# Layer 1's down projection turned round: activations stationary, 512 weight columns moving, tokens on partitions

## The chip, the cores and the metric

The kernel runs on one core of a Trainium2 chip. The metric is device time in microseconds (us), lower is better. The program multiplies on TensorE (PE in the profile; its weight loads are listed apart, as PEld). ScalarE (ACT) and VectorE (DVE) split operands, evict PSUM and do the elementwise work, GpSimd (POOL) does some elementwise work and moves data, and SyncE (SP) issues the weight transfers.

## The reference

Two transformer layers over 256 context tokens and 256 latent tokens with 1024 channels. The end of a layer, which is what matters here:

```python
def conv_ffn(h, w_up, w_conv, w_down):
    u = dwconv3(h @ w_up, w_conv)
    return (u[..., :D_FF] * jax.nn.silu(u[..., D_FF:])) @ w_down      # D_FF = 2816

        f_l = conv_ffn(modulate(rmsnorm(xl, norm_ffn_pre[l]), mod_l[3], mod_l[4]), ffn_up[l], ffn_conv[l], ffn_down[l])
        xl = xl + mod_l[5] * rmsnorm(f_l, norm_ffn_post[l])
```

In the last layer only the 256 latent tokens are computed from the mixer on, and only `xl` is returned, as tokens x channels.

## The kernel before, in words

All activations lie with channels on the 128 partitions and tokens along the free axis: `X` is 8 tiles of 128 channels, each 512 tokens wide (context first, latent tokens from column 256). A projection computes one tile of 128 output channels: for each of its input tiles k the weights' 128x128 tile is the stationary operand and the tokens are the moving operand. In layer 0 that is 512 columns, in layer 1 from the gates on 256.

Products keep float32 accuracy with three matmuls in the type fp32r. Each operand is split in a high part (a copy rounded to fp32r, on ACT) and a low part (the rest, a subtraction on DVE), and hi x hi, hi x lo and lo x hi are added in PSUM: lines 2192, 2193 and 2194 in `project`. The activations' parts are `H2` for the up projection and `UA`/`UB` (the function `hidden`) for the down projection.

Weights come in blocks through `ring`, three slots of 128 x 2048 floats, by SP's queue (line 786). A slot is loaded again once DVE has made the low part of the last half of the old block. From `ring` the weights are split by halves (1024 columns, or 768 for the last of a down tile): ACT writes `whi` (line 1007), DVE `wlo` (line 1520). There are three buffers of each (`SPLIT = 3`), so a half can be split when PE is done with the half three before it; ACT waits for that on `mm_done` or `w_used`. The order of all three engines is fixed in the code: `job_list` numbers the PSUM jobs, one bank each in turn out of eight, and `split_until(n)` stands at chosen places among the other work of ACT and DVE.

The up projection of layer 1 is 44 jobs `("up", 1, j, g)` of 24 matmuls, j = 0 to 21, g = 0 and 1. For every j ACT scales the middle tap out of PSUM (line 1483), DVE adds the two neighbours (lines 2126 and 2128), ACT takes the silu of g = 1 (line 1488), POOL multiplies (line 961), ACT writes the product's high part (line 1470) and DVE the low part (line 2116, `product_lo`). PE does not wait for the last product until the down projection needs it.

The down projection is 8 jobs `("down", 1, j)`, one for each 128 output channels, of 22 x 3 matmuls with 256 columns moving. Each tile's weights are three blocks. ACT squares the result (line 978, `SQF`) and copies it (line 1497, `F`). DVE sums the squares of tiles 1 to 6 while PE goes on, and two matmuls with ones (`sum_squares`, line 2173) add the rest over the partitions, so that every partition holds each token's sum. ACT makes 1/sqrt of it with a logarithm and an exponential (`norm_root`, lines 984 and 987), DVE multiplies `F` by it and adds the gained result to `X` (`residual`, lines 1580 and 1586, eight tiles), and POOL stores each tile (line 964). The host transposes the result.

## Time and profile before

| | us |
|---|---|
| median of 3 runs | 1661.35 |
| lowest, highest | 1660.43, 1665.12 |
| span of the profiled execution | 1664.0 |
| PE, PEld busy in it | 1592.1, 1325.7 |
| DVE, ACT, POOL busy in it | 926.5, 792.8, 312.5 |

The profiled execution is one of its own; its span is what is given of its time, and it lies 2.65 us above the median. A matmul's duration in the trace includes its way through the array, so successive matmuls overlap, and what one costs is the distance between two starts. PE is therefore read by starts, and the other engines by durations and by what ended the idle time in front of them.

### The profile page before, as it was taken

The numbers are of one execution on the slowest core, as the hardware profiler recorded it, in microseconds if no ns is written. First come the engines' busy times: TensorE is split into PE (matmuls) and PEld (weight loads), VectorE is DVE, ScalarE is ACT, GpSimd is POOL, SyncE is SP. The second block draws the span as 40 slices with busy tenths as digits, with TensorE's granted clock in tenths as the row PEclk, the third lists the DMA queues.
The fourth block names the chain that finished last, engine by engine and source line by source line (L and its number), as shares of the span: only waits on it lengthen the run. The fifth ranks groups of instructions, "written<-read, shape, count | busy, mean of one in ns | idle before, by whom it ended". The sixth has DMA issues, their size and how long they took to land.

```text
span 1664.0 us, 33369 instructions
## 1 busy us (share of the span) xinstructions
PE 1592.1 (96%) x14226; PEld 1325.7 (80%) x14226; DVE 926.5 (56%) x1473; ACT 792.8 (48%) x1311; POOL 312.5 (19%) x256
## 2 busy tenths in 40 slices
PE   6999999999899999999999999999989899999997
PEld 3788767777678887888888885987876789899997
DVE  3273455565475568655553226645765366568754
ACT  4332456473354266444343225425764454566652
POOL 0160235413110000212222000402432220012201
PEclk9999999998999999999999999999997999999999
DMA  9752334223762352332226343933413295545463
GB/s 335 179 176 78 118 108 153 81 80 104 250 221 93 109 193 73 102 102 92 87 76 111 105 133 102 285 102 123 150 38 129 71 312 173 198 163 177 166 179 113
DMA packets 230738, 234.43 MB, mean 141 GB/s; under 512 B 6144, under 2 KB 217472, under 8 KB 230592
## 3 DMA queue, kind: packets, MB, share of 16 engines
q1 hardware_dynamic: 210720, 190.09, 35.2%
q0 software_dynamic: 15264, 35.92, 7.9%
q10 hardware_dynamic: 4608, 6.29, 1.1%
q8 instruction: 114, 1.87, 0.5%
q14 instruction: 32, 0.26, 0.0%
HBM read 216.55 MB, written 15.73 MB: 140 GB/s over the span
## 4 chain that ended last, share of the span: by engine, by line
PE 70%; DVE 3%; ACT 3%; issue 2%; DMA 1%; POOL 0%; ACTq 0%; DVEq 0%; POOLq 0%
PE ps L2192 17%; PE ps L2193 16%; PE ps L2194 16%; PE ps L2595 2%; PE ps L2241 2%; PE ps L2441 2%; PE ps L2429 1%; PE ps L2481 1%; PE ps L2403 1%; PE ps L2590 1%; PE ps L2588 1%; PE ps L2589 1%; PE ps L2217 1%; PE ps L2219 1%; PE ps L2218 1%
## 5 line engine op out<-in xcount | busy, mean ns | idle before, releaser
L1007 ACT ACTIVATE whi<-ring 128x1024 fp32r<-128x1024 f32 (+1 forms) x264 | 274.9, 1045 | 488.2 <-PE ps L2194 443.6
L1520 DVE TENSOR_TENSOR wlo<-ring,whi 128x1024 fp32r<-128x1024 f32 (+1 forms) x264 | 328.0, 1246 | 182.2 <-ACT whi L1007 181.5
L2192 PE MATMUL ps<-H,whi 128*128 128x256 f32 (+1 forms) x640 | 214.4, 335 | 1.8 <-DVE wlo L1520 1.8
L2193 PE MATMUL ps<-H,whi 128*128 128x256 f32 (+1 forms) x640 | 214.2, 335 | 0.0
L2194 PE MATMUL ps<-H,wlo 128*128 128x256 f32 (+1 forms) x640 | 214.2, 335 | 0.0
L2192 PE MATMUL ps<-HR,whi 128*128 128x512 f32 (+1 forms) x568 | 202.1, 356 | 0.5 <-DVE wlo L1520 0.3
L2194 PE MATMUL ps<-HR,wlo 128*128 128x512 f32 (+1 forms) x568 | 198.3, 349 | 0.0
L2193 PE MATMUL ps<-HR,whi 128*128 128x512 f32 (+1 forms) x568 | 198.2, 349 | 0.0
L2192 PEld LDWEIGHTS ps<-H,whi 128*128 128x128 f32 x640 | 121.5, 190 | 14.5 <-issue 2.3
L2193 PEld LDWEIGHTS ps<-H,whi 128*128 128x128 f32 x640 | 121.5, 190 | 12.3
L2194 PEld LDWEIGHTS ps<-H,wlo 128*128 128x128 f32 x640 | 121.5, 190 | 12.0
L2192 PEld LDWEIGHTS ps<-HR,whi 128*128 128x128 f32 x568 | 107.5, 189 | 18.1 <-issue 3.8
L2193 PEld LDWEIGHTS ps<-HR,whi 128*128 128x128 f32 x568 | 107.6, 189 | 14.0 <-issue 0.7
L2194 PEld LDWEIGHTS ps<-HR,wlo 128*128 128x128 f32 x568 | 107.5, 189 | 14.0
L899 POOL TENSOR_SCALAR pr<-pr,stat 128x512 f32<-128x512 f32 (+1 forms) x48 | 72.2, 1516 | 233.2 <-DVE stat L1792 233.2
L2192 PE MATMUL ps<-UA,whi 128*128 128x512 f32 (+1 forms) x320 | 107.6, 336 | 0.0
L2193 PE MATMUL ps<-UA,whi 128*128 128x512 f32 (+1 forms) x320 | 107.5, 336 | 0.0
L2194 PE MATMUL ps<-UA,wlo 128*128 128x512 f32 (+1 forms) x320 | 107.5, 336 | 0.0
L961 POOL TENSOR_TENSOR CU<-CU,rs 128x512 f32<-128x512 f32 (+1 forms) x22 | 39.4, 1789 | 289.0 <-ACT rs L1488 289.0
L2192 PE MATMUL ps<-HG,whi 128*128 128x512 f32 (+1 forms) x256 | 87.9, 343 | 0.9 <-DVE YB L1935 0.7
L2194 PE MATMUL ps<-HG,wlo 128*128 128x512 f32 (+1 forms) x256 | 86.0, 336 | 0.0
L2193 PE MATMUL ps<-HG,whi 128*128 128x512 f32 (+1 forms) x256 | 86.0, 336 | 0.0
(363 smaller groups left out, 3142.0 us busy)
## 6 DMA issues: line engine op xcount, KB each, us to landing
ring<-in_ffn_up SPq DMA_DIRECT2D x44, 1024.0 KB, 5.0
ring<-in_w_gate SPq DMA_DIRECT2D x32, 1024.0 KB, 6.6
ring<-in_ada_w SPq DMA_DIRECT2D x32, 1024.0 KB, 5.1
ring<-in_w_in SPq DMA_DIRECT2D x24, 1024.0 KB, 6.6
ring<-in_ffn_down SPq DMA_DIRECT2D x32, 512.0 KB, 3.7
ada<-in_ada_w SPq DMA_DIRECT2D x8, 1024.0 KB, 11.6
WB<-in_w_branch POOLq DMA_DIRECT2D x8, 1024.0 KB, 6.9
ring<-in_w_o SPq DMA_DIRECT2D x8, 1024.0 KB, 5.3
```

Source lines behind the costliest of these rows:

```text
L899: pool.tensor_scalar(pr[:, u % 4, 0:nk], pr[:, u % 4, 0:nk], stat[:, 2, u % 4:u % 4 + 1], None, ALU.mult).then_inc(p_ready, 1)
L961: pool.tensor_tensor(u, u, (rs, rt)[j % 2][:, c0:c1], ALU.mult).then_inc(u_ready, 1)
L1007: act.activation(whi[HALF_SLOT[m]][:, 0:kn, :], ring[:, SLOT[raw] % RING, 0:kn, P * half:P * half + P], ACT.Copy).then_inc(hi_done, 1)
L1520: dve.tensor_tensor(wlo[HALF_SLOT[m]][:, 0:kn, :], ring[:, SLOT[raw] % RING, 0:kn, P * half:P * half + P], whi[HALF_SLOT[m]][:, 0:kn, :].b ...
L2192: pe.matmul(o[:, c0:c1], hi[:, i, :], part(0, k), start=(k == 0), stop=False)
L2193: pe.matmul(o[:, c0:c1], hi[:, i, :], part(1, k), start=False, stop=False)
L2194: last = pe.matmul(o[:, c0:c1], lo[:, i, :], part(0, k), start=False, stop=(k == kn - 1))
L2217: pe.matmul(o, hi[:, k, :], part(0, k)[:, c0:c1], start=(k == 0), stop=False)
L2218: pe.matmul(o, hi[:, k, :], part(1, k)[:, c0:c1], start=False, stop=False)
L2241: last = pe.matmul(o[STRIP * g:STRIP * g + STRIP, 0:SLOT_N], cpad[:, k, :], w[:, k, :], start=(k < STRIPS), stop=(k >= KT - STRIPS))
L2441: last = pe.matmul(o[side(y), x, CH2 * b:CH2 * b + CH2].rearrange("k (g n) -> k g n", n=z), LM1[side(x), 2 * p + y, b, 0:CH], even_blocks( ...
L2595: last = pe.matmul(o[:, c0:c1], wb[:, 2 * i + k, P * (j % 2):P * (j % 2) + P], YB[:, 2 * i + k, c0:c1], start=(k == 0), stop=(k == 1))
```

## The change

Only the end of layer 1 changes. The hidden activations of 128 tokens become the stationary operand (two token blocks, b = 0 and 1), and 512 output channels of the weights move (two channel halves, h = 0 and 1). One PSUM bank holds 128 tokens x 512 channels, so there are four jobs `("out", h, b)` of 66 matmuls. The two token blocks are worked side by side in each half h, so that each split half of weights (two k tiles x 512 channels) serves 12 matmuls; for the last three halves of h = 1 (`LAST_PAIRS`) block 0 is finished first and then block 1.

With tokens on partitions the sum of squares lies along the free axis. ACT squares each job with an accumulated sum, and the norm is a [128 x 1] column; `sum_squares` of layer 1 goes. What has to be turned round for it is made during the up projection: four jobs `("xt", n)` behind up j = 3 to 6 transpose the latent half of `X`, which ACT writes over the context half, and two jobs `("row", n)` behind j = 8 and 9 spread the per-channel gain over all partitions by a product of ones with diagonal matrices that DVE makes at j = 0 to 7. The output is stored as tokens x channels by SP, in four pieces.

```diff
@@ job_list
         for j in range(FT):
             jobs += [("up", l, j, 0), ("up", l, j, 1)]
-        jobs += [("down", l, j) for j in range(8)]
-        jobs += [("ss", l, 3)] + FILL.get(("end", l, 0), [])
+            if l == LAYERS - 1:
+                jobs += [("xt", n) for n, at in enumerate(TURN_AT) if at == j]
+                jobs += [("row", n) for n, at in enumerate(ROW_AT) if at == j]
+        if l == LAYERS - 1:
+            jobs += [("out", h, b) for h in range(2) for b in range(2)]
+        else:
+            jobs += [("down", l, j) for j in range(8)]
+            jobs += [("ss", l, 3)] + FILL.get(("end", l, 0), [])
...
@@ SP
+                elif k == "out":
+                    k0, k1 = 4 * name[2], min(4 * name[2] + 4, FT)
+                    src = a["ffn_down"][LAYERS - 1, k0 * P:k1 * P, name[1] * WIDE:(name[1] + 1) * WIDE]
...
+            for b in range(2):
+                for h in range(2):
+                    sp.wait_ge(out_made, 2 * b + h + 1)
+                    sp.dma_start(out[P * b:P * b + P, WIDE * h:WIDE * h + WIDE], OM[:, b, h, :]).then_inc(stored, 16)
+            sp.wait_ge(stored, 16 * 4)
@@ POOL
-            for i in range(KT):
-                pool.wait_ge(x_ready, 24 + i + 1)
-                pool.dma_start(out[i * P:(i + 1) * P, :], X[:, i, CTX:T]).then_inc(stored, 16)
-            pool.wait_ge(stored, 16 * KT)
@@ ACT
+                    if l == LAYERS - 1 and j - 1 in TURN_AT:
+                        n = TURN_AT.index(j - 1)
+                        s = filled(act, ("xt", n)).rearrange("p (i t) -> p i t", i=2)
+                        act.activation(X[:, 2 * n:2 * n + 2, 0:CTX], s, ACT.Copy).then_inc(frees(("xt", n)), 1)
...
+                    def out_square(h, b):
+                        s = filled(act, ("out", h, b))
+                        if 2 * h + b:
+                            act.wait_ge(out_sq, 2 * h + b)
+                        act.activation(OSQ[:, :], s, ACT.Square, accum_out=stat[:, 0, 2 * b + h:2 * b + h + 1]).then_inc(out_sq, 1)
+
+                    first = first_down(l)
+                    split_until(first + K_PAIRS + SPLIT + 1)
+                    out_square(0, 0)
+                    out_square(0, 1)
+                    split_until(first + 2 * K_PAIRS)
+                    for b in range(2):
+                        out_square(1, b)
+                        act.wait_ge(out_bias, b + 1)
+                        act.wait_ge(out_sq, 3 + b)
+                        act.activation(stat[:, 1, 2 + b:3 + b], stat[:, 0, 2 * b + 1:2 * b + 2], ACT.Ln,
+                                       bias=stat[:, 1, b:b + 1], scale=1.0 / DM).then_inc(out_log, 1)
+                        act.wait_ge(out_log, b + 1)
+                        act.activation(stat[:, 2, b:b + 1], stat[:, 1, 2 + b:3 + b], ACT.Exp, scale=-0.5)\
+                           .then_inc(out_root, 1)
@@ DVE
+                    if l == LAYERS - 1 and j < KT:
+                        dve.tensor_scalar(DIAG[:, j, :], K("ident"), amod[:, 3, j, 1:2], None, ALU.mult).then_inc(diag_made, 1)
                 product_lo(FT - 1)
+                if l == LAYERS - 1:
+
+                    def out_scale(h, b):
+                        s = filled(dve, ("out", h, b))
+                        emptied(dve, ("row", h))
+                        dve.wait_ge(out_sq, 2 * h + b + 1)
+                        dve.tensor_tensor(OM[:, b, h, :], s, ROW[:, h, :], ALU.mult).then_inc(out_scaled, 1)
+
+                    first = first_down(l)
+                    split_until(first + K_PAIRS + SPLIT)
+                    for b in range(2):
+                        out_scale(0, b)
+                        dve.tensor_scalar(stat[:, 1, b:b + 1], stat[:, 0, 2 * b:2 * b + 1], 1.0 / DM, EPS,
+                                          ALU.mult, ALU.add).then_inc(out_bias, 1)
+                    split_until(first + 2 * K_PAIRS)
+                    for n in range(KT // 2):
+                        emptied(dve, ("xt", n))
+                    for b in range(2):
+                        out_scale(1, b)
+                        dve.wait_ge(out_scaled, 3 + b)
+                        dve.wait_ge(out_root, b + 1)
+                        for h in range(2):
+                            o = OM[:, b, h, :].rearrange("p (i n) -> p i n", n=P)
+                            x = X[:, 4 * h:4 * h + 4, P * b:P * b + P]
+                            dve.scalar_tensor_tensor(o, o, stat[:, 2, b:b + 1], x, ALU.mult, ALU.add).then_inc(out_made, 1)
+                    continue
@@ PE
+            def turn_x(j):
+
+                for n in [n for n, at in enumerate(TURN_AT) if at == j]:
+                    o = job(("xt", n))
+                    pe.wait_ge(x_ready, 24)
+                    for i in range(2):
+                        for b in range(2):
+                            last = pe.transpose(o[:, CTX * i + P * b:CTX * i + P * b + P],
+                                                X[:, 2 * n + i, CTX + P * b:CTX + P * b + P], K("ident"))
+                    done(last)
+                for n in [n for n, at in enumerate(ROW_AT) if at == j]:
+                    o = job(("row", n))
+                    for i in range(4):
+                        pe.wait_ge(diag_made, 4 * n + i + 1)
+                        last = pe.matmul(o[:, P * i:P * i + P], K("ones"), DIAG[:, 4 * n + i, :], start=True, stop=True)
+                    done(last)
+
+            def project_tokens(l):
+
+                for h in range(2):
+                    outs = [job(("out", h, b), b) for b in range(2)]
+                    tiles = []
+                    together = K_PAIRS - LAST_PAIRS * h
+                    order = [(n, x, b) for n in range(together) for x in range(2) for b in range(2)]
+                    order += [(n, x, b) for b in range(2) for n in range(together, K_PAIRS) for x in range(2)]
+                    for n, x, b in order:
+                        if n == len(tiles):
+                            m = half_no(("out", h, 1)) + n
+                            pe.wait_ge(lo_done, m + 1)
+                            tiles.append((whi[HALF_SLOT[m]], wlo[HALF_SLOT[m]]))
+                        k, (hi, lo) = 2 * n + x, tiles[n]
+                        if h == 0 and b == 0:
+                            pe.wait_ge(u_lo, FT * l + k + 1)
+                        u = [hidden(part, k)[:, CTX + P * b:CTX + P * b + P] for part in range(2)]
+                        pe.matmul(outs[b], u[0], wide(hi, x), start=(k == 0), stop=False)
+                        pe.matmul(outs[b], u[0], wide(lo, x), start=False, stop=False)
+                        last = pe.matmul(outs[b], u[1], wide(hi, x), start=False, stop=(k == FT - 1))
+                        if k == FT - 1:
+                            done(last)
+                        elif x and b:
+                            last.then_inc(w_used, 1)
```

How the engines' orders change is shown at three places. First PE at the end of the program, before: the last matmuls of tile 7, then the product of ones with the squares (`SQF`).

```order
L2194 MATMUL ps<-UB_70,wlo2_85 128x256
L2192 MATMUL ps<-UB_70,whi2_76 128x256
L2193 MATMUL ps<-UB_70,whi2_76 128x256
L2194 MATMUL ps<-UB_70,wlo2_85 128x256
L2173 MATMUL ps<-SQF_73,con 128x256 x2
L401 UNCONDITIONAL_BRANCH
```

In the projection to `out` now, the same operands in 512 columns; `UA_69` and `UB_70` are the stationary side here. Nothing of PE's follows the last of these jobs, so the product with `SQF` is gone.

```order
L2361 MATMUL ps<-whi2_76,UA_69 128x512
L2362 MATMUL ps<-wlo2_85,UA_69 128x512
L2363 MATMUL ps<-whi2_76,UA_69 128x512
L2361 MATMUL ps<-whi0_74,UB_70 128x512
L2362 MATMUL ps<-wlo0_83,UB_70 128x512
L2363 MATMUL ps<-whi0_74,UB_70 128x512
```

PE behind up j = 8 now: one of the six inserted jobs, between the last matmuls of that up job and the first of the next (`con` holds the ones).

```order
L2297 MATMUL ps<-H2_68,whi0_74 128x256
L2298 MATMUL ps<-H2_68,wlo0_83 128x256
L2341 MATMUL ps<-DIAG_93,con 128x128 x4
L2296 MATMUL ps<-H2_68,whi1_75 128x256
L2297 MATMUL ps<-H2_68,whi1_75 128x256
```

In front of it no break stood between up jobs. The four transposing jobs read `L2334 MATMUL ps<-con,X_49 128x128 x4` at such a place. Next DVE at the turn from the up to the down projection, before: the last low parts of the hidden activations (`UB`), then the low part of the third half of the down weights (`wlo2`).

```order
L2128 SCALAR_TENSOR_TENSOR rt<-ps,vec,rt 128x255
L2116 TENSOR_TENSOR UB_70<-CU_71,UB_70 128x256 x2
L1520 TENSOR_TENSOR wlo2_85<-ring,whi2_76 128x768
L1520 TENSOR_TENSOR wlo0_83<-ring,whi0_74 128x1024
L1520 TENSOR_TENSOR wlo1_84<-ring,whi1_75 128x1024
```

And now. The order is the same, and the third half is 1024 columns long.

```order
L2204 SCALAR_TENSOR_TENSOR rt<-ps,vec,rt 128x255
L2192 TENSOR_TENSOR UB_70<-CU_71,UB_70 128x256 x2
L1597 TENSOR_TENSOR wlo2_85<-ring,whi2_76 128x1024
L1597 TENSOR_TENSOR wlo0_83<-ring,whi0_74 128x1024
L1597 TENSOR_TENSOR wlo1_84<-ring,whi1_75 128x1024
```

Last, DVE in the middle and at the end of the down projection now. `OM` is the output tile, `stat` the [128 x 1] numbers.

```order
L1597 TENSOR_TENSOR wlo1_84<-ring,whi1_75 128x1024
L2217 TENSOR_TENSOR OM_95<-ps,ROW_94 128x512
L2223 TENSOR_SCALAR stat<-stat 128x1
L2217 TENSOR_TENSOR OM_95<-ps,ROW_94 128x512
L2223 TENSOR_SCALAR stat<-stat 128x1
L1597 TENSOR_TENSOR wlo2_85<-ring,whi2_76 128x1024
```

```order
L1597 TENSOR_TENSOR wlo0_83<-ring,whi0_74 128x1024
L2217 TENSOR_TENSOR OM_95<-ps,ROW_94 128x512
L2235 SCALAR_TENSOR_TENSOR OM_95<-OM_95,stat,X_49 128x512 x2
L2217 TENSOR_TENSOR OM_95<-ps,ROW_94 128x512
L2235 SCALAR_TENSOR_TENSOR OM_95<-OM_95,stat,X_49 128x512 x2
L418 UNCONDITIONAL_BRANCH
```

Where eight pairs of 256-wide instructions closed DVE's program, three 512-wide ones now stand behind the last PSUM job, and the two scalings of h = 0 stand before the low part of half 14.

## Rows read from the trace of the kernel before

**Rows 1.** The page, second part: the clock granted to PE, in 40 slices.

```profile
PEclk9999999998999999999999999999997999999999
```

**Rows 2.** Waits of PE from 1440 us on: total, times, longest.

```profile
PE ps L2192 <- DVE wlo L1520: 1.8, 1, 1.8
```

**Rows 3.** Timeline of PE: start us, us, engine line op; first down matmul.

```profile
1588.35 0.28 PE L2192 MATMUL ps<-UA,whi 128*128 128x256 f32 x1
```

**Rows 4.** Timeline of PE, the last down matmul and the sums.

```profile
1651.76 0.28 PE L2194 MATMUL ps<-UB,wlo 128*128 128x256 f32 x1
1651.88 1.33 PE L2173 MATMUL ps<-SQF,con 128*128 128x256 f32 x4
```

**Rows 5.** Timelines of ACT, DVE and POOL behind it.

```profile
1652.08 0.38 ACT L978 ACTIVATE SQF<-ps 128x256 f32<-128x256 f32 x1 [6.45 <-PE ps L2194]
1653.76 0.42 ACT L987 ACTIVATE rs<-rt 128x256 f32<-128x256 f32 x1
...
1654.30 0.76 DVE L1580 TENSOR_TENSOR F<-F,rs 128x256 f32<-128x256 f32 x2 [7.89 <-ACT rs L987]
...
1659.36 0.88 DVE L1586 SCALAR_TENSOR_TENSOR X<-F,amod,X 128x256 f32<-128x256 f32 x2
...
1660.79 0.54 POOL L964 DMA_DIRECT2D out<-X  x1
```

**Rows 6.** Timeline of PE in layer 0's down projection, 19 starts, first and last.

```profile
929.85 0.39 PE L2194 MATMUL ps<-UB,wlo 128*128 128x512 f32 x1
...
933.93 0.39 PE L2194 MATMUL ps<-UA,wlo 128*128 128x512 f32 x1
```

**Rows 7.** Timeline of PE around six float32 transposes (12 instructions).

```profile
1101.74 0.28 PE L2194 MATMUL ps<-HR,wlo 128*128 128x256 f32 x1
1101.87 1.47 PE L2319 MATMUL ps<-con,Z 128*128 128x128 f32 x12
1103.10 0.48 PE L2192 MATMUL ps<-HR,whi 128*128 128x512 f32 x1
1103.41 0.39 PE L2193 MATMUL ps<-HR,whi 128*128 128x512 f32 x1
```

**Rows 8.** Timelines of ACT and DVE at the turn to the down projection.

```profile
1586.31 1.06 ACT L1007 ACTIVATE whi<-ring 128x1024 fp32r<-128x1024 f32 x1 [0.53 <-DMA ring<-in_ffn_down]
...
1588.63 0.85 ACT L1007 ACTIVATE whi<-ring 128x768 fp32r<-128x768 f32 x1 [0.90 <-PE ps L2194]
1589.38 0.46 ACT L1483 ACTIVATE rt<-ps,vec 128x256 f32<-128x256 f32 x1
...
1592.61 1.28 ACT L1490 ACT_TABLE_LOAD   x1
...
1588.68 1.22 DVE L1520 TENSOR_TENSOR wlo<-ring,whi 128x1024 fp32r<-128x1024 f32 x1
1589.88 0.48 DVE L2126 SCALAR_TENSOR_TENSOR rt<-ps,vec,rt 128x255 f32<-128x255 f32 x1
...
1592.63 0.42 DVE L2116 TENSOR_TENSOR UB<-CU,UB 128x256 fp32r<-128x256 f32 x1 [1.42 <-ACT UB L1470]
1592.97 0.95 DVE L1520 TENSOR_TENSOR wlo<-ring,whi 128x768 fp32r<-128x768 f32 x1
```

**Rows 9.** Timeline of ACT: an activation of a bank with its accumulated sum.

```profile
1199.40 0.69 ACT L1224 ACTIVATE pr<-ps,stat 128x512 f32<-128x512 f32 x1
1199.97 0.21 ACT L1224 ACTIVATION_READ_ACCUMULATOR pr<-ps,stat 128x1 f32 x1
```

**Rows 10.** DVE groups by form: count, then busy us, mean ns, idle before.

```profile
L1994 DVE TENSOR_TENSOR GB<-GB,ps 128x512 f32<-128x512 f32 x16 | 11.0, 687 | 4.9 <-ACT GB L1372 4.6 <-PE ps L2590 0.2
...
L2128 DVE SCALAR_TENSOR_TENSOR CU<-ps,vec,CU 128x510 f32<-128x510 f32 x22 | 16.5, 749 | 0.8
```

**Rows 11.** DMA issues: KB each, median us from issue to landing.

```profile
gsave<-rt ACTq DMA_DIRECT2D x8, 256.0 KB, 2.5
...
out<-X POOLq DMA_DIRECT2D x8, 128.0 KB, 2.0
```

More of the change, by code:

```diff
@@ L332, in blocks_of @@
         return [(("down", l, job[2], q), 0) for q in range(3)]
+    if k == "out" and job[2] == 1:
+        return [(("out", job[1], n // 2), n % 2) for n in range(K_PAIRS)]
     return []
@@ L381, in half_no, with first_down @@
     return HALF[blocks_of(job)[0]]
+def first_down(l):
+    return half_no(("down", l, 0) if l < LAYERS - 1 else ("out", 0, 1))
 def fused_split(l, j):
```

62 lines of the change are left out of this document (50 added, 12 removed).

## The prediction

> **What bounds the kernel now.** I read the page's clock row first, then PE's waits, then timelines around the down projection of layer 1 and behind it. The granted clock is at its upper level, 2.4 GHz, in all but a few slices [rows 1], so no term below is a matter of the clock. From 1440 us on PE waits for a low part of weights once, 1.8 us, just behind the first three up jobs, and never again until the down projection is over [rows 2]: it starts a 256-wide matmul every 0.120 us. The first down matmul starts at 1588.35 [rows 3], the 528th and last at 1651.76 [rows 4]: 63.41 us for 527 steps, 0.1203 each, a stream without a hole. So in this stretch a microsecond on PE is a microsecond of the kernel. ACT and DVE have time to spare as sums, but not at each place, see below.
>
> Behind the last matmul stands a tail in which the engines work one after the other: the sums on PE to 1653.2, ACT, sixteen DVE operations from 1654.30 to 1660.24, and the last store, issued at 1660.79 [rows 4, 5]. From the end of PE's stream (1651.88) to the end of the span (1664.0) it takes 12.1 us; 3.2 of them lie behind the start of the last store's issue.
>
> **Part 1, the matmuls.** 8 x 22 x 3 = 528 of 256 columns become 4 x 22 x 3 = 264 of 512. The columns are the same in number, the instructions half. Layer 0's down projection has the same loads of 128 columns and the same operand kinds in 512 columns: 18 steps from 929.85 to 933.93, 0.2267 each [rows 6]. 264 x 0.2267 = 59.8 against 528 x 0.1201 = 63.4: **-3.5**. That the moving side is now weights and the stationary side activations changes no size, so I take this price; its bounds are -3.6 and 0, the latter if a 512-wide one cost two 256-wide ones.
>
> Both rows say that a matmul costs its columns at 2.4 GHz (106.7 and 213.3 ns) and 13.4 ns more. By the Trainium skill (TensorE: Matmul & The Clock Gate, "Wait — 56ns, not 53.3ns?") that fixed part is about 2.5 ns at the full clock, and half as many instructions would save 264 x 2.5 ns = 0.7 us in place of 3.5. The trace does not agree: 13.4 ns at both widths [rows 4, 6].
>
> **Part 2, the six inserted jobs.** Four jobs of four float32 transposes, and two of four float32 products of ones with a diagonal, 128 columns each. A float32 call is two instructions: six transposes show as 12, from 1101.87 to the next start at 1103.10, 0.103 each; the fp32r matmul behind them takes 0.31 to its successor instead of 0.23 [rows 7]. So a job is 8 x 0.103 + 0.08 + 0.01 = 0.92. The products with ones I take at the same price: the four instructions of the sums at the end, 256 columns each, take 1.33 with the last one's way through the array (about 0.4) [rows 4], some 0.23 per step, half of which is 0.115 for 128 columns. Six jobs make **+5.5**, and all of it lies on the path, since PE has no hole where they stand. Bounds: 4.9 (eight by 0.103 alone) and 6.6 (if each change of type cost 0.1 at both sides).
>
> Beside them ACT evicts six banks and DVE makes eight diagonals. ACT's eviction is of the kind of 0.69 us without the accumulated read [rows 9]; a 128x128 scaling on DVE is not in the trace and lies below a 0.48 us neighbour operation [rows 8]. Both get 0.92 us more of PE's time for each inserted job, and what they delay is a split that is ready some 3 us early. I count nothing. Without that cover each eviction would cost 0.6.
>
> **Part 3, the turn from up to down.** This is the place where splits are late. The third half of the down weights can be copied only when the last up matmul is over: hi at 1588.63, 0.85 us for 768 columns. Behind it in ACT's order is the scaling of the last up tile, at 1589.38; DVE's part of that tile follows the low part of the second half (1588.68 + 1.22 = 1589.90) at 1589.88 without idle time. The silu, POOL's product, its high part and its low part (1592.63) come next, and only then the third low part, 1592.97 + 0.95 = 1593.92 [rows 8]. PE needed it two halves after 1588.35, 5.76 later, at 1594.11: 0.2 us in time. Now the third half has 1024 columns. The high part takes 1.06 instead of 0.85, so the chain behind it moves by 0.21, and the low part takes 1.22 instead of 0.95: ready at 1594.4 on the old scale. PE needs it after two halves of 12 x 0.2267 = 2.72, at 1588.35 + 5.44 = 1593.79. **+0.7** with the signal. Bounds: 0, if the chain does not move, and 1.5, if the first wait is passed on to the fourth half. I do not expect the latter: ACT's table load, at 1592.61 for 1.28 [rows 8], moves by 0.21 too, the high part of half 3 ends by 1595.2 and its low part by 1596.5, and PE wants it 2.72 behind 1594.4, at 1597.1.
>
> After that a half has to be copied and subtracted in 5.44 us from the release of its buffer (1.06 + 1.22 + 0.1 = 2.4), a margin of 3 us. It narrows twice. In the middle ACT does half 14 (released 2.72 behind the turn to h = 1) and then two squares; DVE does two scalings between them and only then the low part of half 14: 2.72 + 1.1 + 0.8 + 0.8 + 0.8 + 1.3 = 7.5 against a need at 8.16. And the last half is released when block 0's separate stretch begins, ready 2.4 later, wanted after 12 matmuls, 2.72. Both pass, by 0.6 and 0.3; I count 0, and up to 0.5 in the range. Transfers are the same bytes in half as many issues, asked for earlier than before.
>
> **Part 4, the tail.** `sum_squares`, the sixteen DVE operations and POOL's eight issues go. What is now behind PE's stream, for block 1 alone: the last matmul leaves the array 0.39 behind its start, 0.16 behind the stream's end; ACT sees it 0.04 later. Square with accumulation 0.57 + 0.21 = 0.78 [rows 9], at 0.98. Then DVE's scaling from PSUM 0.69 [rows 10] to 1.71, beside ACT's logarithm and exponential of one column. These two are not in the trace: by the nearest row, the one-column read of 0.21 [rows 9], they end at 1.50; with the 0.42 of 256 columns [rows 5] each they would end at 1.9, 0.2 late. Then two 512-wide scale-and-adds of 0.75 [rows 10], the second started 0.66 after the first: 2.50 and 3.16. The store is issued at 3.20. The last store before took 3.2 from the start of its issue to the end of the span; a 256 KB store of ACT's queue takes 2.5 to landing where the 128 KB one took 2.0 [rows 11], so 3.2 to 3.7. End at 6.4 to 6.9, say 6.6: **-5.5**. Bounds: 6.0 (Square as short as 0.58 and everything else at its lowest) and 7.6 (every signal and small operation 0.1 more), so -6.1 to -4.5. Block 0 does not interfere: its last 18 matmuls are over 4.1 us ahead, and its own square, scaling and two additions take 3.
>
> The stores move from POOL's queue to SP's. By the Trainium skill (DMA: Bandwidth & Descriptors, "Specifications") the first byte comes after about 1 us from GpSimd's queue and about 0.6 from SP's or ACT's, which would make the tail 0.4 shorter. The rows do not bear it out: 2.0 from POOL, 2.5 from ACT with twice the bytes [rows 11].
>
> **Sum.** -3.5 + 5.5 + 0.7 - 5.5 = **-2.8**. The profiled span 1664.0 becomes 1661.2. The median of the runs is 2.65 below that span; every term is a distance on a path that is the same in any run, so I take the sum to the median: 1661.35 - 2.8 = **1658.5**. All bounds together give -4.8 to +4.1 (with the 0.5 for narrow places), 1656.5 to 1665.4. A difference under 0.3% (5 us) is about what a measurement of this kernel cannot tell from none.
>
> **Rivals.**
> A. *The inserted jobs are hidden.* If PE's step in the up projection were held by the splits and not by its own work, six jobs would fit in for nothing: -8.3, 1653. For it: every half passes two engines that have other work in between. Against it: PE has no idle time there, and the only wait is before up 3 [rows 2]. A weaker form, jobs at half price and a tail of 6.0, comes to -6.
> B. *Late halves, all along.* A half is now released by the last of 12 matmuls of both blocks; if hi and lo together take more than 5.44 us from the release, PE waits at every half. The first wait above is such a case (5.8 us). If the other 19 halves were late by the same 0.7, that is +13.3: 1671.8. Against it: outside the turn nothing stands between hi and lo, and 2.4 is far from 5.44. In the mild form only the middle and the last half are late by a microsecond each: +2, 1660.5, still no change.
> C. *The tail does not shrink*, because the 512-wide steps and the larger store take what the eight tiles took: +2.7, 1664. For it: fewer, larger steps overlap less. Against it: three DVE steps of 2.1 us in sum stand against 5.9.
> D. *A matmul's fixed part is small*, so that Part 1 gives 0.7 us: -2.8 + 2.8 = 0, 1661.4. In rows this needs 512 columns at 0.2375, where they show 0.2267.
>
> **How the numbers follow.** My forecast 0.70, A 0.12, B 0.07 (0.05 of it in the strong form), C 0.06, D 0.05. Faster by over 0.3% are A and the lower end of my own (0.13): 0.25. Slower are B's strong form and a part of C beyond its number: 0.08. The rest, 0.67, is within 0.3%. The range leaves out the strong forms of A and B: 1654 to 1664.5.
>
> **What would show it.** Steps of 0.227 in the new matmuls and about 60.5 us from first to last; one wait of PE for a low part, 0.7 us, at the third half, and no other; six breaks of 0.92 in the up stream, which from first to last is 5.5 longer; 6.6 us from the end of PE's stream to the end of the span. Wrong I would be most by a break of another price, by waits at more than one half, or by a store that lands late.

## The result, and the profile after

| kernel | median us | runs | lowest to highest |
|---|---|---|---|
| before | 1664.44 | 11 | 1658.30 to 1670.22 |
| changed | 1653.96 | 11 | 1649.19 to 1667.38 |

The ratio is 0.9948, with a 95% interval of 0.9925 to 0.9972: 8.6 us less, 4.7 to 12.5. The two medians lie 10.5 apart; 8.6 is what the ratio gives. The forecast was 2.8 us less and 1658.5 us, with a range of 1654.0 to 1664.5. The median of 1653.96 fell on the range's lower end, and the sign was right. The forecast started from 1661.35, the median of three runs, where eleven runs have 1664.44. Taken as differences, its range goes from 7.4 less to 3.2 more, and 8.6 less lies outside. Two later measurements of the same kernel gave 0.9967 and 0.9974 (below), so the 8.6 is the high one of three. They are 5.5 and 4.3 us and lie inside. The mean of the three, 0.9963, is 6.1 us.

The profiled spans are 1664.0 and 1652.2. These 11.8 us must not be read as the worth of the change. The program is the same up to layer 1's up projection, and yet its first up matmul starts at 1459.05 in the one trace and at 1452.04 in the other. So the span is cut at four places, and only the last three parts are compared:

| us | before | changed | difference | predicted |
|---|---|---|---|---|
| start to first up matmul (same work) | 1459.05 | 1452.04 | -7.0 | 0 |
| up: to the first down matmul | 129.30 | 132.89 | +3.6 | +5.5 |
| down: first to last matmul's start | 63.41 | 60.46 | -2.95 | -2.8 |
| tail: from there to the end of the span | 12.24 | 5.90 | -6.3 | -5.5 |

For the changed kernel 132.89 is the up part in another trace of it (the experiment "changed kernel again"). In the first trace it was 133.80, because 3.4 us passed at half the clock just behind the first three up jobs. The forecast counted the last two parts from the end of PE's stream; counted from the last start, as here, it is -2.9 and -5.4. Spans are given to 0.1 us, so the tails are no more exact than that. The sum of the changed parts is -5.7, against -2.8 predicted. So the jobs are cheaper by 1.9 and the tail is shorter by 0.8 than forecast, and the down stream is nearly as forecast.

The page of the changed kernel: busy time of each engine, then the clock granted to PE in 40 slices, which answers to [rows 1].

```profile
PE 1586.0 (96%) x13990; PEld 1312.6 (79%) x13990; DVE 926.5 (56%) x1467; ACT 792.9 (48%) x1309; POOL 309.4 (19%) x248
...
PEclk8999999999799999999999999999999999999999
```

The dip that [rows 1] have in their 31st slice is not there. The dips move from one execution to the next. A table by windows (us, then busy time and count of PE, PEld, DVE, ACT and POOL, then granted clock, DMA share, GB/s) shows one such place, in code that the change does not touch. Before:

```profile
1200.00:1300.00 100.00, 88.25 (x2145) 70.97 (x2145) 62.59 (x130) 56.31 (x105) 34.91 (x30) 0.91 0.24 77
```

Changed, the second row being the stretch at the start of the up projection:

```profile
1200.00:1300.00 100.00, 87.68 (x2362) 73.49 (x2363) 65.62 (x135) 60.82 (x114) 35.80 (x31) 1.00 0.25 82
1462.00:1467.00 5.00, 4.29 (x23) 4.32 (x24) 4.46 (x8) 2.66 (x4) 1.32 (x1) 0.66 0.63 205
```

The two kernels are some microseconds apart in the program here, but the clock tells enough: at 0.91 of the full clock up to 0.09 x 100 = 9 us of PE's work are lost, and PE got through 217 fewer matmuls. The second row has 0.66 in 5 us: with levels of 1 and 0.5 that is 3.4 us at half the clock. One stretch makes most of the 7.0 us. DVE runs the same operations in both programs up to here. One of them starts at 1253.50 before and at 1253.18 changed, and the 60th behind it at 1296.33 and 1289.87: 6.1 us arise in between, and the kernel before ran at half the clock from 1260 to 1277 (0.51 in that stretch, 1.00 in the changed kernel). Its own repeat below has 1.00 there and is 6.9 us ahead of it by 1296. Such stretches are scatter: over all the traces of this study the first up matmul starts between 1451.3 and 1466.9.

PE's waits from 1440 us on in the changed kernel, leaving out two of 0.4 us on other work (total us, times, longest), against [rows 2]:

```profile
PE ps L2296 <- DVE wlo L1597: 1.8, 1, 1.8
PE ps L2361 <- DVE wlo L1597: 0.5, 1, 0.5
```

The wait behind the first three up jobs is as before. One wait has come in, and it stands at the third half of the down projection. PE's timeline there (start us, us, engine, line, operation), the turn of [rows 3, 8]:

```profile
1591.08 0.39 PE L2363 MATMUL ps<-whi,UA 128*128 128x512 f32 x1
1591.95 0.50 PE L2361 MATMUL ps<-whi,UA 128*128 128x512 f32 x1 [0.49 <-DVE wlo L1597]
1592.29 0.39 PE L2362 MATMUL ps<-wlo,UA 128*128 128x512 f32 x1
```

From start to start that is 0.87 where a step is 0.23, and the step behind the wait is 0.34. The wait so costs 0.64 + 0.11 = 0.75 and not the 0.5 listed. DVE says why: the last hidden product's low part stands ahead of the third half's, as the prediction had it.

```profile
1590.34 0.43 DVE L2192 TENSOR_TENSOR UB<-CU,UB 128x256 fp32r<-128x256 f32 x1 [1.43 <-ACT UB L1516]
1590.68 1.22 DVE L1597 TENSOR_TENSOR wlo<-ring,whi 128x1024 fp32r<-128x1024 f32 x1
```

Behind it the stream has no hole: 1585.84 to 1646.30 is 60.46 for 263 steps, and 0.64 of it is the wait itself. That leaves 0.2274 a step (0.2270 without the slow step behind the wait), where [rows 6] gave 0.2267.

Now the inserted jobs, in PE's timeline of the changed kernel. The first is a job of transposes, the second one of products with ones.

```profile
1478.54 0.28 PE L2298 MATMUL ps<-H,wlo 128*128 128x256 f32 x1
1478.66 0.60 PE L2334 MATMUL ps<-con,X 128*128 128x128 f32 x4
1479.02 0.36 PE L2296 MATMUL ps<-H,whi 128*128 128x256 f32 x1
1479.22 0.28 PE L2297 MATMUL ps<-H,whi 128*128 128x256 f32 x1
...
1509.08 0.28 PE L2298 MATMUL ps<-H,wlo 128*128 128x256 f32 x1
1509.20 1.05 PE L2341 MATMUL ps<-DIAG,con 128*128 128x128 f32 x8
1510.01 0.36 PE L2296 MATMUL ps<-H,whi 128*128 128x256 f32 x1
1510.21 0.28 PE L2297 MATMUL ps<-H,whi 128*128 128x256 f32 x1
```

Both jobs hold four calls. The products are eight instructions, the transposes four. From the job's start to the second successor, less that successor's usual 0.12, the first costs 1479.22 - 1478.66 - 0.12 = 0.44 us and the second 1510.21 - 1509.20 - 0.12 = 0.89. The successor itself takes 0.20 instead of 0.12, which is the 0.08 of [rows 7]. That it comes from the change of type is not shown: the kernel before has the same 0.20 behind a short halt without one (below), and the wait above is followed by a slow step too. The six jobs cost 4 x 0.44 + 2 x 0.89 = 3.5 us. The measured +3.6 is close to it, but short halts add to one side and to the other; the experiment with the jobs alone sorts them out.

The tail, on ACT, DVE and SP, against [rows 4, 5]:

```profile
1646.30 0.39 PE L2363 MATMUL ps<-whi,UB 128*128 128x512 f32 x1
...
1646.72 0.60 ACT L1551 ACTIVATE OSQ<-ps 128x512 f32<-128x512 f32 x1 [2.77 <-PE ps L2363]
1647.21 0.19 ACT L1551 ACTIVATION_READ_ACCUMULATOR OSQ<-ps 128x1 f32 x1
1647.50 0.29 ACT L1562 ACTIVATE stat<-stat 128x1 f32<-128x1 f32 x1
1647.83 0.20 ACT L1565 ACTIVATE stat<-stat 128x1 f32<-128x1 f32 x1
...
1647.54 0.69 DVE L2217 TENSOR_TENSOR OM<-ps,ROW 128x512 f32<-128x512 f32 x1 [1.94 <-ACT OSQ L1551]
1648.27 1.42 DVE L2235 SCALAR_TENSOR_TENSOR OM<-OM,stat,X 128x512 f32<-128x512 f32 x2
...
1649.71 0.33 SPq L834 DMA_DIRECT2D out<-OM  x1
```

Read from top to bottom it is one chain without slack. The issue starts 3.41 behind the last matmul's start; the prediction had 3.43 (3.20 behind the stream's end). From that issue to the end of the span it is 2.5, where 3.2 to 3.7 was counted. The DMA table (KB each, median us from issue to landing), beside [rows 11]:

```profile
out<-OM SPq DMA_DIRECT2D x4, 256.0 KB, 2.1
```

### The profile page after: what moved, and what is told of

Same layout as the page of the kernel before. It is cut to its first block, busy times and chain, and to the rows that moved or that the text cites. A ratio compares the mean times of both kernels' runs of the same rounds, so it can differ in the third digit from the quotient of the medians.

```text
span 1652.2 us, 32882 instructions
## 1 busy us (share of the span) xinstructions
PE 1586.0 (96%) x13990; PEld 1312.6 (79%) x13990; DVE 926.5 (56%) x1467; ACT 792.9 (48%) x1309; POOL 309.4 (19%) x248
## 4 chain that ended last, share of the span: by engine, by line
PE 70%; DVE 3%; ACT 3%; issue 3%; DMA 1%; POOL 0%; ACTq 0%; DVEq 0%; POOLq 0%
PE ps L2296 15%; PE ps L2298 15%; PE ps L2297 15%; PE ps L2741 2%; PE ps L2587 2%; PE ps L2387 2%; PE ps L2575 1%; PE ps L2361 1%; PE ps L2627 1%; PE ps L2363 1%; PE ps L2362 1%; PE ps L2734 1%; PE ps L2736 1%; PE ps L2735 1%; PE ps L2549 1%
## 5 line engine op out<-in xcount | busy, mean ns | idle before, releaser
L2298 PEld LDWEIGHTS ps<-H,wlo 128*128 128x128 f32 x640 | 122.3, 191 | 12.2
L2297 PEld LDWEIGHTS ps<-H,whi 128*128 128x128 f32 x640 | 122.2, 191 | 12.2
L1010 POOL TENSOR_TENSOR CU<-CU,rt 128x512 f32<-128x512 f32 (+1 forms) x22 | 39.7, 1805 | 140.4 <-ACT rt L1534 140.4
L2202 DVE SCALAR_TENSOR_TENSOR CU<-ps,vec,CU 128x510 f32<-128x510 f32 (+1 forms) x44 | 27.1, 616 | 62.7 <-ACT CU L1529 62.7
L2296 PE MATMUL ps<-UA,whi 128*128 128x512 f32 x160 | 62.2, 389 | 0.0
```

Of the source, the lines that this page charges most:

```text
L1010: pool.tensor_tensor(u, u, (rs, rt)[j % 2][:, c0:c1], ALU.mult).then_inc(u_ready, 1)
L2202: link(dve.scalar_tensor_tensor(o[:, :, 1:256], s[:, :, 0:255], vc(l, "ffn_conv", 22 * g + j), o[:, :, 1:256], ALU.mult, ALU.add))
L2296: pe.matmul(o[:, c0:c1], hi[:, i, :], part(0, k), start=(k == 0), stop=False)
L2297: pe.matmul(o[:, c0:c1], hi[:, i, :], part(1, k), start=False, stop=False)
L2298: last = pe.matmul(o[:, c0:c1], lo[:, i, :], part(0, k), start=False, stop=(k == kn - 1))
```

## The experiments

The theory: each part's worth is that of the table above, for the causes that the prediction gave, with the jobs at the price of the instructions they really issue and the last store cheaper on SP's queue. The rivals: the first measurement's -8.6 us is more than these parts (a gain that repeats but is not in them), the jobs are partly hidden, the down stream gains by its operands' roles and not by its width, and the store is short for another reason than its queue. In the text "up", "down" and "tail" are the three parts of the table above, each from the experiment's own trace. Waits and parts come from one trace; ratios are from 12 runs of a kernel against the kernel before on the same chip. Where no ratio is given, the kernel ran once, and only its trace is used.

**The changed kernel again.** No edit.

> The changed kernel once more, on the same chip as the next three. Theory (the change acts only from layer 1's up projection on): the trace's parts, inserted jobs +3.3, down stream -2.8, tail -6.5, add up to -6 us against before (-3 to -9 with the scatter), and the first matmul of the up projection starts at times that overlap with those of the unchanged kernel. Rival (the change also shortens what stands ahead of it, where the two profiled spans differ by 7.0 us): -12, with that start 7 us earlier again.

Measured 1659.02 against 1664.99, ratio 0.9967 (0.9945 to 0.9989): -5.5 us. The first result's size does not hold, its sign does. The parts of the trace are up 132.89, down 60.46, tail 5.87. Its list of waits has one more than the first trace: 0.3 us for a low part of up weights, at 1564.

**The kernel before again.** No edit.

> The kernel before, unchanged, as a measure of scatter. Both theories: 0 us, within 3. What tells them apart is where the up projection of layer 1 starts in its trace: theory, anywhere between 1450 and 1460; rival, at 1459 again.

1664.99, ratio 1.0008 (0.9983 to 1.0033). The trace starts its up projection at 1451.30 where the first trace of the same kernel did at 1459.05. Down 63.48 and tail 12.26 repeat to 0.1. So the start-up part scatters by 8 us without any change of code, and the parts behind it are what may be compared.

**The six jobs alone,** put into the kernel before, their results unused.

```diff
             jobs += [("up", l, j, 0), ("up", l, j, 1)]
+            if l == LAYERS - 1:
+                jobs += [("xt", n) for n, at in enumerate(TURN_AT) if at == j]
+                jobs += [("row", n) for n, at in enumerate(ROW_AT) if at == j]
...
+                    if l == LAYERS - 1 and name[3] == 1:
+                        turn_x(name[2])
```

> Before, with only the six inserted jobs, their evictions and the eight diagonals added; their results are not used, and the down projection, norm and output are the old ones. Theory now: a float32 transpose is one instruction and not two, four of them cost 0.44 us and four products with ones 0.89, together +3.5 us. The prediction's price: +5.5. Rival A (hidden behind the splits): 0.

Up 132.44, which is +3.1 us; down 63.40 and tail 12.27 are those of before. Timed, 1.0015 (0.9988 to 1.0041), +2.5 us. The jobs are on the path, as forecast, at 0.44 and 0.89 each and not 0.92. That the changed kernel has +3.6 and this one +3.1 lies in short halts of PE at the border of two halves. The list of waits leaves out the shortest, so they are read by starts. Before, then the changed kernel again:

```profile
1544.83 0.28 PE L2194 MATMUL ps<-H,wlo 128*128 128x256 f32 x1
1545.09 0.36 PE L2192 MATMUL ps<-H,whi 128*128 128x256 f32 x1
1545.29 0.28 PE L2193 MATMUL ps<-H,whi 128*128 128x256 f32 x1
```

```profile
1563.72 0.28 PE L2298 MATMUL ps<-H,wlo 128*128 128x256 f32 x1
1564.32 0.36 PE L2296 MATMUL ps<-H,whi 128*128 128x256 f32 x1 [0.32 <-DVE wlo L1597]
```

The kernel before has this halt and one at 1498.46 (0.35 to the next start), with the slow step behind each 0.5 us together. The six jobs alone have none, and the changed kernel again has the one of 0.60, which is 0.6 with its slow step. Without the halts the jobs cost 3.7 here and 3.5 to 3.6 there: within 0.2 it is one price. Rival A in its full form (hidden, 0) falls; what it called its weaker form, jobs near half price, is close to what happened, but for another reason: the transposes have half the instructions.

**Down matmuls 256 wide again,** in the changed kernel, for the 20 middle k-tiles: 240 more instructions, everything else as changed.

```diff
+                            for c in (slice(0, 256), slice(256, 512)):
+                                pe.matmul(outs[b][:, c], u[0], wide(hi, x)[:, c], start=False, stop=False)
+                                pe.matmul(outs[b][:, c], u[0], wide(lo, x)[:, c], start=False, stop=False)
+                                last = pe.matmul(outs[b][:, c], u[1], wide(hi, x)[:, c], start=False, stop=False)
```

> The changed kernel with 256 columns moving in k tiles 1 to 20 of each output job (each 512-wide matmul there as two of 256), the roles of the operands and the tail as changed: 240 matmuls more. Theory (each matmul has a fixed 13.4 ns): 240 x 13.4 ns = 3.2 us longer than the changed kernel in the down stream, so about -3 against before. Rival D (a fixed part of 2.5 ns): 0.6 longer. A third, the gain is from the activations being stationary: no difference.

Down 63.39 against 60.46: +2.93 us, 12.2 ns for each matmul added. The wait at the third half is down to 0.2, by starts from 0.64 to 0.41; with these 0.23 put back it is 3.16 us, 13.2 ns each, where the prediction has 13.4. Two rows of its timeline, one step apart:

```profile
1600.05 0.28 PE L2367 MATMUL ps<-whi,UA 128*128 128x256 f32 x1
1600.17 0.28 PE L2368 MATMUL ps<-wlo,UA 128*128 128x256 f32 x1
```

Same operands in the same roles, half the columns, 0.12 again. So what Part 1 gains comes from the number of instructions alone, and nothing comes from which operand stands still. Rival D, a small fixed part, falls. The whole kernel is 0.9987 (0.9963 to 1.001) of before.

**The kernel before with its stores on SP's queue** instead of POOL's.

```diff
+            for i in range(KT):
+                sp.wait_ge(x_ready, 24 + i + 1)
+                sp.dma_start(out[i * P:(i + 1) * P, :], X[:, i, CTX:T]).then_inc(stored, 16)
```

> Before, with the eight output stores issued by SP in place of POOL, all else the same. In before the end of the span came 3.2 us behind the start of the last store's issue, in the changed kernel (SP, 256 KB) 2.5. Theory (the queue makes the difference, not the form of the output): 2.4 to 2.6 here too, and the tail from the last matmul's start 12.2 minus 0.7 = 11.5. Rival (rows of 2 KB in four stores land sooner than eight of 1 KB): 3.2 stays, and the tail is 12.2.

The tail is 10.73 in place of 12.26: -1.5 us, twice what was expected. Its last operation on DVE, the last issue, and its row of the DMA table:

```profile
1652.87 0.88 DVE L1586 SCALAR_TENSOR_TENSOR X<-F,amod,X 128x256 f32<-128x256 f32 x2
...
1653.78 0.41 SPq L789 DMA_DIRECT2D out<-X  x1
...
out<-X SPq DMA_DIRECT2D x8, 128.0 KB, 1.7
```

DVE ends at 1653.75 and SP issues 0.03 later. In the kernel before DVE ends at 1660.24 and POOL starts at 1660.79 [rows 5], 0.55 later, since an issue takes it 0.54 and it still had one to give. From the start of the issue to the end it is 2.2, not 3.2. Landing took 1.7 and not 2.0 (median of eight stores); of the last store, by the trace's landing events, 1.8 and not 2.1, and the span ended 0.4 behind it and not 1.1. So three things add up: 0.5 for a queue that ran behind, 0.3 in landing, and 0.7 between the landing and the end of the span. What takes these 0.7 at POOL's end is not shown.

**Only DVE's third low part put ahead of the last hidden product.**

```diff
+                if l == LAYERS - 1:
+                    split_until(first_down(l) + SPLIT)
                 product_lo(FT - 1)
```

> The changed kernel with DVE's low part of the third half of the down weights put ahead of the last low part of the hidden activations. Theory (the one wait in the new down stream is DVE's order at the turn): the wait of 0.5 us goes, and the stream from first to last matmul falls from 60.46 to 59.7 (263 steps of 0.2267 and the slower first ones). Rival (the half comes late from the ring or from ACT): no difference, the wait stays.

A miss. The wait at the third half is gone, and another of 0.6 us stands at the fourth half; down is 60.58. DVE, POOL, ACT and PE of this kernel:

```profile
1598.08 1.22 DVE L1597 TENSOR_TENSOR wlo<-ring,whi 128x1024 fp32r<-128x1024 f32 x1
...
1598.36 1.53 POOL L1010 TENSOR_TENSOR CU<-CU,rt 128x256 f32<-128x256 f32 x1 [4.23 <-ACT rt L1534]
...
1599.93 0.42 ACT L1516 ACTIVATE UB<-CU 128x256 fp32r<-128x256 f32 x1 [1.64 <-POOL CU L1010]
1600.36 1.28 ACT L1544 ACT_TABLE_LOAD   x1
1601.66 2.96 ACT L1054 ACTIVATE whi<-ring 128x1024 fp32r<-128x1024 f32 x3
...
1604.04 0.50 PE L2363 MATMUL ps<-whi,UA 128*128 128x512 f32 x1 [0.60 <-DVE wlo L1597]
```

The same POOL product in the kernel before:

```profile
1591.41 0.74 POOL L961 TENSOR_TENSOR CU<-CU,rt 128x256 f32<-128x256 f32 x1 [4.00 <-ACT rt L1488]
```

The move put DVE's subtraction beside POOL's product, and the product took 1.53 instead of 0.74. ACT's high part, table load and fourth high part are a row behind it, and all moved by that. The Trainium skill (SBUF — State Buffer, "Who interferes with whom") says that a DVE instruction with two SBUF inputs contends with a GpSimd instruction that reads SBUF; this trace agrees.

**Third and fourth half split early on ACT and DVE alike.**

```diff
+                if l == LAYERS - 1:
+                    split_until(first_down(l) + SPLIT + 1)
                 product_hi(FT - 1)
...
+                if l == LAYERS - 1:
+                    split_until(first_down(l) + SPLIT + 1)
                 product_lo(FT - 1)
```

> The changed kernel with both the third and the fourth half of the down weights split ahead of the last hidden product, on ACT and on DVE. With only DVE's third low part ahead, the wait was not gone: it came at the fourth half, 0.6 us, as POOL's product took 1.53 us in place of 0.74 beside DVE's subtraction, and the table load and the fourth high part stood behind it. Theory (ACT's order puts the fourth half behind the product and the table load): no wait in the down stream, 59.8 us from first to last matmul. Rival (a half cannot come earlier, as the loop of release, copy and subtraction is full): a wait of about 0.5 us remains at the third, fourth or fifth half.

PE waits nowhere in the down projection. Down is 59.68: the one wait listed at 0.5 was worth 60.46 - 59.68 = 0.78 us, the 0.75 read from its starts.

**Two transpose jobs ahead of the up projection, two behind its first three jobs.**

```diff
+        if l == LAYERS - 1:
+            jobs += [("xt", n) for n in range(TURN_NOW)]
         for j in range(FT):
-            jobs += [("up", l, j, 0), ("up", l, j, 1)]
+            jobs += [("up", l, j, 0)]
+            if l == LAYERS - 1 and j == 1:
+                jobs += [("xt", n) for n in range(TURN_NOW, 4)]
+            jobs += [("up", l, j, 1)]
```

> The changed kernel with two transposing jobs ahead of the up projection, where PE otherwise fills its wait for the normed input with products that nobody reads (one is left of three), and two behind the first three up jobs, where PE waits 1.8 us for a low part. The two jobs with ones stay. Theory (an inserted job costs its PE time only where PE has no hole): the four cost nothing, 4 x 0.44 = 1.8 us of the stretch from the first up matmul to the first down matmul go, of the 3.5 that six jobs cost there. Rival (what the jobs cost is their evictions on ACT): the same stretch as in the changed kernel, or longer, as ACT has more to do early.

A miss for the first pair: up is 133.67 and PE lost 6 us ahead of it. PE's timeline, then the operation on DVE for which it waited:

```profile
1454.77 0.93 PE L2344 MATMUL ps<-con,X 128*128 128x128 f32 x7
...
1461.66 1.19 PE L2323 MATMUL ps<-con 128*128 128x256 f32 x2 [5.96 <-issue]
...
1473.21 1.04 PE L2344 MATMUL ps<-con,X 128*128 128x128 f32 x8
1475.14 0.35 PE L2306 MATMUL ps<-H,whi 128*128 128x256 f32 x1 [0.89 <-DVE wlo L1607]
...
1461.30 0.29 DVE L1617 TENSOR_TENSOR mod<-ps,vec 128x4 f32<-128x4 f32 x3
```

Jobs take PSUM banks in turn. Two jobs more ahead of the up projection shifted every later job by two banks, and the next up job got a bank whose modulation sums DVE reads out only behind the norm, at 1461.30 to 1461.59. PE went on at 1461.66. The granted clock was 0.81 from 1462 to 1475, so that part of the stretch ran at 1.2 GHz. The trace calls it "issue", so the reading rests on that match of times and on the program's order of banks. By that order the third up job has bank 7 here, last held by a modulation job, where it has bank 5 in the changed kernel, last held by the norm's sums. The second pair cost nothing: the wait there is 0.9 of 1.8, and the pair takes 0.88. Of the up part's 133.67 some 2.3 are the clock (4.7 us of it at half), which leaves 131.3, near the 131.1 that was expected.

**All four transpose jobs behind the first three up jobs,** where PE waits 1.8 us anyway.

```diff
+            jobs += [("up", l, j, 0)]
+            if l == LAYERS - 1 and j == 1:
+                jobs += [("xt", n) for n in range(4)]
+            jobs += [("up", l, j, 1)]
```

> The changed kernel with all four transposing jobs behind the first three up jobs, where PE waits 1.8 us for the next low part, and none ahead of them. In the kernel with two of them ahead of the up projection PE stood 6 us longer. Theory (an inserted job costs its PE time only where PE has no hole, and the 6 us were a bank held by a modulation job that DVE empties after the norm): no such wait now, 0.2 us left of the 1.8, and 1.8 us less than the 132.9 of the changed kernel from the first up matmul to the first down matmul, where the clock is at its upper level. Rival (their evictions cost): 132.9 or more.

Up is 131.15 against 132.89: -1.74. PE's wait in the up projection of this kernel (total us, times, longest):

```profile
PE ps L2298 <- DVE wlo L1599: 0.2, 1, 0.2
```

The wait of 1.8 is down to 0.2: 4 x 0.44 fits into it.

**No separate stretch at the end:** block 0 and block 1 end together.

```diff
-LAST_PAIRS = 3
+LAST_PAIRS = 0
```

> The changed kernel with both token blocks side by side to the end (LAST_PAIRS = 0), so that block 0 ends 0.7 us ahead of block 1 and not 4.1. Theory (block 0's work hides behind block 1's last 18 matmuls): DVE has two scalings and four additions of 0.7 each left, the tail grows by about 1.5 us, and the down stream stays at 60.5. Rival (the tail is set by the last store's way alone): the tail stays at 5.9 from the last matmul's start.

The tail is 7.24, +1.37. DVE at the end:

```profile
1653.53 0.69 DVE L2217 TENSOR_TENSOR OM<-ps,ROW 128x512 f32<-128x512 f32 x1 [5.92 <-ACT OSQ L1551]
1654.26 1.42 DVE L2235 SCALAR_TENSOR_TENSOR OM<-OM,stat,X 128x512 f32<-128x512 f32 x2
1655.59 0.68 DVE L2217 TENSOR_TENSOR OM<-ps,ROW 128x512 f32<-128x512 f32 x1
1656.31 1.42 DVE L2235 SCALAR_TENSOR_TENSOR OM<-OM,stat,X 128x512 f32<-128x512 f32 x2
```

Both blocks' operations now stand behind PE's stream. In the changed kernel block 0's lie beside the last 18 matmuls, as Part 4 said.

**Both moves together** (transposes behind the first three jobs, two halves split early).

> Both moves, the transposing jobs behind the first three up jobs and the third and fourth half split early. Theory: -1.8 and -0.7 against the changed kernel, which was 6 us faster than before: about -8.5 us, ratio 0.995. Rival (the moves only shift waits): -6 as the changed kernel.

1654.76 against 1662.16, ratio 0.9944 (0.9917 to 0.9971): -9.3 us. Up 132.28 with a stretch at half the clock, down 59.69, tail 5.84. It is the best version.

**The changed kernel beside it.** No edit.

> The changed kernel for the third time, beside the kernel with both moves. Theory (the parts of the trace sum to -5.8 to -6.4): a ratio of 0.9963, as between 0.9948 and 0.9967 of the first two times. Rival (the first time's -8.6 holds): 0.9948.

1656.86, ratio 0.9974 (0.9947 to 1.0001). The two moves' 2.5 us show in the parts (-1.74 and -0.78). The timed difference is 2.1, and the two intervals overlap, so by time alone it is not told from none.

**What the scatter is.** Each run comes with the mean clock granted to PE in it, and over 71 runs of the kernel before the time follows it: mean clock 0.973 to 0.993, time 1675.0 to 1655.5, on a line of 1.05 us for each 0.001, with 2.2 us of scatter left. 35 runs of the changed kernel lie on a line of 1.02. Compared at one clock, 0.985, with one slope for all:

| kernel | at clock 0.985 | against before, +- two standard errors | sum of the parts |
|---|---|---|---|
| before | 1662.1 | | |
| changed | 1657.6 | -4.5 +- 0.9 | -5.7 |
| six jobs alone | 1666.0 | +3.9 +- 1.3 | +3.1 |
| 256 wide | 1661.8 | -0.2 +- 1.3 | -3.3 |
| both moves | 1655.4 | -6.7 +- 1.3 | -8.2 |

The order is that of the parts. Each figure lies above them, by 0.8 to 1.5 us and once by 3.1. The traces show why most of it is the line overcorrecting. The mean clock counts the tail, in which PE has nothing left to do. There the clock falls to half, and the kernels with the old tail spend longer in it. The end of the kernel before and the tail of the changed one, by windows (columns as above):

```profile
1656.40:1664.00 7.60, 0.00 (x0) 0.00 (x0) 3.84 (x11) 0.00 (x0) 3.78 (x7) 0.50 0.40 138
```

```profile
1646.30:1652.10 5.80, 0.38 (x2) 0.00 (x0) 2.11 (x3) 1.19 (x4) 0.00 (x0) 0.87 0.40 150
```

Before, 7.6 us at half take 0.0023 off the mean clock, 3.8 / 1664, and cost PE no work. In the three traces of the changed kernel it is 0.0002 to 0.0006, in that of both moves 0.0004, of 256 wide 0.0010, of the six jobs alone 0.0019. At 1.05 us for each 0.001 the comparison so takes away too much from the gain: an estimated 1.9 us for the changed kernel and for both moves, 1.3 for 256 wide, 0.4 for the jobs alone. Put right, the four are -6.4, +3.5, -1.5 and -8.6, beside parts of -5.7, +3.1, -3.3 and -8.2. Only 256 wide stays outside its interval, by 0.5, and that remainder is open.

## Why the prediction was right, and where it was off

**Part 1, the matmuls: right.** -3.5 was predicted. 264 steps at 0.2274 are 60.0 against 63.4, -3.4. The experiment at 256 columns shows the cause that Part 1 named, the 13 ns that every instruction costs beside its columns (13.2 there).

**Part 2, the six jobs: the failed term of the sum.** Predicted +5.5, measured +3.6 and +3.1, and 3.5 to 3.7 in both when the short halts are taken out. The step that failed is "A float32 call is two instructions: six transposes show as 12". It is true of a product and not of a transpose. The 12 instructions of [rows 7], called six transposes in the prediction and in that group's heading, are 12 transposes. The count in the row was right and the count read from the code was not. The other steps held: 0.10 an instruction (0.09 for a transpose), 0.08 for the slow step behind, whatever its cause, and no hole to hide them in. "PE has no hole where they stand" was read from a list that leaves out the shortest waits; by starts there were two, of 0.5 us together. With four instructions for a transpose job the same working gives 4 x (4 x 0.103 + 0.08) + 2 x 0.92 = 3.8. The lower bound of 4.9 was too high for the same reason.

**Part 3, the turn: right in place, cause and size.** One wait, at the third half, by ACT's and DVE's order: 0.7 predicted, 0.5 listed, 0.78 by taking it away. No other half of the down weights was late, so rival B falls in both forms; in three traces of the new kernels one half of the up weights was, 0.3 us in the list and 0.5 by starts. The experiment with only DVE's part moved shows how little margin the place has: 0.8 us more on POOL passes the wait on to the next half, which Part 3 had as a bound.

**Part 4, the tail: right up to the last store, too long behind it.** Predicted -5.5, measured -6.3 or -6.4. The issue came at 3.41 where 3.43 was worked out. The step that failed is the price of the store, "3.2 to 3.7": it took 2.5. The 3.2 of the kernel before was read from the start of POOL's issue and moved to SP's queue as if queue and engine had no part in it. The experiment with the old kernel's stores on SP shows that they do: 2.2 from the issue. So, as measured in the old kernel, 1.5 of the tail's 6.4 come from the queue, and the rule of the Trainium skill (DMA: Bandwidth & Descriptors, "Specifications") that the prediction set aside had the right sign, 2.0 to 1.7 in landing for the same 128 KB. The prediction compared 128 KB on POOL with 256 KB on ACT, two things at a time. The kernel before's own table had the row of one size, for ACT's queue:

```profile
gsave<-rs ACTq DMA_DIRECT2D x8, 128.0 KB, 1.7
```

That is the 1.7 of SP's queue in the experiment, against 2.0 from POOL's. And 256 KB from ACT's queue stand there twice, at the 2.5 that was used and at 2.0. Rival C, that the tail stays, falls.

**The sum.** -2.95 + 3.6 - 6.3 = -5.7 against -2.8. Both errors went the same way, 1.9 and 0.8. The rest between -5.7 and the first measurement's -8.6 did not repeat: the two repeats have -5.5 and -4.3 (0.9967 and 0.9974 of before), and the comparison at one clock -4.5, or an estimated -6.4 with the tail's share of the clock put right. The changed kernel's runs in the first measurement had a mean clock of 0.9864, against 0.9848 and 0.9836 in the repeats, which is 1.7 to 2.9 us at 1.05 for each 0.001; the clocks of the runs of before beside them are not on record, so that this was the whole of it is likely and not shown. The weaker form of rival A stood at -6, the nearest number of all, for a reason that was not the one at work.

## What to carry to other kernels

Count a row's instructions against calls of which you are sure before you take a price per call from it: the same four calls were four instructions as transposes and eight as products. Price a final store from the queue that will issue it, and keep size and queue apart. Where spans scatter by more than the change is worth, cut them at marks that both programs share, and ask of each part how well it repeats: down and tail to 0.1 us here, the up part to 0.5. Before a mean clock is used to compare kernels, leave out of it the stretches in which TensorE has nothing to do.

## What the runs showed that was not expected

- Work put into an engine's idle time is free only if the banks behind it still fall right: two transpose jobs of 0.88 us cost 6 us of waiting where they shifted the turn of the PSUM banks, and nothing in the place where they did not.
- A product on POOL took 1.53 us beside a subtraction on DVE, and 0.74 without it.
- Identical code up to the same matmul took 1451.3 to 1466.9 us. Of a run's time, 1.05 us goes with each 0.001 of the mean granted clock. Where PE had work, 17 us at half the clock cost 6 to 7 us; in the tail, 7.6 us at half cost nothing and still lowered the mean by 0.0023.
- An activation of one column takes 0.20 (exponential) to 0.29 us (logarithm), and the read of an accumulated sum 0.19.
